# Banded attention heads: value products with the values stationary, and one run of scores per query tile

## The edit

The four heads are taken in the order 0, 2, 1, 3, so that two heads of different key-value heads follow one another. The values become stationary: 64 columns of them for one key-value head fill one half of the array's columns, and the transposed probabilities of 128 queries move. The two key-value heads write partitions 0 to 63 and 64 to 127 of the same bank, in alternating instructions. The result is the output transposed, so ScalarE copies it to memory and TensorE turns it back with two transposes. All four heads' probabilities are kept (`pT_a` with four slots), and all scores of the next tile stand in one run. The final scaling on VectorE (`finish`) is done one tile later.

```diff
-            for h in range(4):
-                add(("pT", l, "A", t, h), 6 + h % 2)
+            for i, h in enumerate(A_ORDER):            # A_ORDER = (0, 2, 1, 3)
+                add(("pT", l, "A", t, h), 6 + i % 2)
...
-    pT_a = sb(sa, "pT_a", [P, 2, 4, P])
+    pT_a = sb(sa, "pT_a", [P, 4, 4, P])
+    oT_a = sb(sa, "oT_a", [P, 2, P])
...
@@ TensorE
-            def values(t, h):
...
-                for j in range(n + 1):
-                    last = nc.tensor.matmul(psum[0:m, bank(o_key), h * HD:(h + 1) * HD], pT_a[:, h % 2, j, 0:m],
-                                            v_a[:, f + j - 1 if j else MT, v0:v0 + HD], start=j == 0, stop=j == n)
-                last.then_inc(a_pv if h < 3 else filled[bank(o_key)], 1)
+            def values(t):
...
+                for r in range(2):
+                    for kv in range(2):
+                        wait_read(pe, ("pT", l, g, t, 2 * kv + r))
+                    for j in range(n + 1):
+                        for kv in range(2):
+                            rs = slice(kv * HD, (kv + 1) * HD)
+                            last = nc.tensor.matmul(psum[rs, b, r * P:r * P + m], v_a[:, f + j - 1 if j else MT, rs],
+                                                    pT_a[:, 2 * kv + r, j, 0:m], start=j == 0, stop=j == n)
+                last.then_inc(a_pv, 1)
+
+            def values_turned(t):
+                m = rows(t)
+                b = bank(("o", l, g, t))
+                pe.wait_ge(a_pv_out, A_TILE[l, t])
+                for r in range(2):
+                    last = nc.tensor.transpose(psum[0:m, b, (2 + r) * P:(3 + r) * P], oT_a[:, r, 0:m], ident[:])
+                last.then_inc(filled[b], 1)
...
                     q_transposes(t + 1)
-                p_transposes(t, 0)
+                p_transposes(t, A_ORDER[0])
+                p_transposes(t, A_ORDER[1])
                 if t + 2 < n_q:
                     project(l, g, "q", t + 2)
                 if last:
                     project(l, "B0", "qk", (0, 0), 0)
-                p_transposes(t, 1)
-                scores(t + 1, 0)
-                values(t, 0)
-                p_transposes(t, 2)
-                values(t, 1)
+                p_transposes(t, A_ORDER[2])
+                p_transposes(t, A_ORDER[3])
+                if not last:
+                    scores(t + 1, 0)
+                    scores(t + 1, 1)
+                values(t)
                 if last:
                     project(l, "B0", "qk", (0, 0), 1)
                 else:
                     project(l, g, "g", t)
-                p_transposes(t, 3)
-                scores(t + 1, 1)
-                values(t, 2)
-                values(t, 3)
+                values_turned(t)
@@ ScalarE
+            def values_out(t):
+                m = rows(t)
+                act.wait_ge(a_pv, A_TILE[l, t])
+                if t:
+                    wait_filled(act, ("o", l, g, t - 1))
+                nc.scalar.copy(oT_a[:, :, 0:m], psum[:, bank(("o", l, g, t)), 0:2 * P]
+                               .rearrange("p (r c) -> p r c", r=2)[:, :, 0:m]).then_inc(a_pv_out, 1)
...
             for t in range(n_q):
-                if t + 1 < n_q:
+                last = t == n_q - 1
+                if not last:
                     q_hi(t + 1)
-                evac_probs(t, 0)
-                evac_probs(t, 1)
-                exps(t + 1, 0)
-                evac_probs(t, 2)
-                exps(t + 1, 1)
-                gate_in((l, g, "g", t))
-                evac_probs(t, 3)
+                else:
+                    gate_in((l, g, "g", t))
+                for h in A_ORDER:
+                    evac_probs(t, h)
+                exps(t + 1, A_ORDER[0])
+                exps(t + 1, A_ORDER[1])
+                values_out(t)
+                exps(t + 1, A_ORDER[2])
+                exps(t + 1, A_ORDER[3])
+                if not last:
+                    gate_in((l, g, "g", t))
                 sigmoid((l, g, "g", t))
-                exps(t + 1, 2)
-                exps(t + 1, 3)
@@ VectorE
             for t in range(n_q):
-                m, i = rows(t), t % 2
                 if t + 1 < n_q:
                     q_lo(t + 1)
+                if t:
+                    finish(t - 1)
                 if t + 2 < n_q:
                     q_rope(t + 2)
-                mask(t + 1, 0)
-                mask(t + 1, 1)
-                gate_bound((l, g, "g", t))
-                mask(t + 1, 2)
-                mask(t + 1, 3)
-                gate_out((l, g, "g", t))
...
+                for h in A_ORDER:
+                    mask(t + 1, h)
+                gate_bound((l, g, "g", t))
+            finish(n_q - 1)
```

More of the change, by code:

```diff
@@ L60 @@
 GE_SLOTS = 3
+A_ORDER = (0, 2, 1, 3)
 def rows(t):
@@ L375 @@
                 + [(l, t) for t in range(q_tiles(l))]])
-A_HEAD = numbered([(l, t, h) for l in range(DEPTH) for t in range(q_tiles(l)) for h in range(4)])
-A_PV = numbered([(l, t, h) for l in range(DEPTH) for t in range(q_tiles(l)) for h in range(3)])
+A_HEAD = numbered([(l, t, h) for l in range(DEPTH) for t in range(q_tiles(l)) for h in A_ORDER])
+A_TILE = numbered([(l, t) for l in range(DEPTH) for t in range(q_tiles(l))])
 A_KV = numbered([(l, t) for l in range(DEPTH) for t in range(TILES)])
@@ L597, in build @@
     a_pv = sem("a_pv")
+    a_pv_out = sem("a_pv_out")
     b_keys = sem("b_keys")
@@ L1050, in scores @@
             def scores(t, p):
-                if t >= n_q:
-                    return
                 f, n = window(t)
@@ L1078, in p_transposes @@
                 last.then_inc(filled[b], 1)
-            def values(t, h):
+            def values(t):
                 f, n = window(t)
                 m = rows(t)
[L1083 to L1087, removed]
-                for j in range(n + 1):
-                    last = nc.tensor.matmul(psum[0:m, bank(o_key), h * HD:(h + 1) * HD], pT_a[:, h % 2, j, 0:m],
-                                            v_a[:, f + j - 1 if j else MT, v0:v0 + HD], start=j == 0, stop=j == n)
-                last.then_inc(a_pv if h < 3 else filled[bank(o_key)], 1)
+                b = bank(("o", l, g, t))
+                wait_free(pe, ("o", l, g, t))
+                for r in range(2):
[9 more added lines that the diff above has]
+                m = rows(t)
+                b = bank(("o", l, g, t))
+                pe.wait_ge(a_pv_out, A_TILE[l, t])
+                for r in range(2):
+                    last = nc.tensor.transpose(psum[0:m, b, (2 + r) * P:(3 + r) * P], oT_a[:, r, 0:m], ident[:])
+                last.then_inc(filled[b], 1)
             for t in [*range(TILES), None]:
@@ L1439, in evac_probs @@
                 wait_filled(act, key)
[L1440 to L1444, removed]
+                if t:
+                    act.wait_ge(a_pv, A_TILE[l, t - 1])
+                src = psum[:, bank(key), :].rearrange("p (k c) -> p k c", k=4)
+                nc.scalar.copy(pT_a[:, h, 0:n + 1, 0:m], src[:, 0:n + 1, 0:m]).then_inc(released[bank(key)], 1)
+            def values_out(t):
+                m = rows(t)
+                act.wait_ge(a_pv, A_TILE[l, t])
+                if t:
                     wait_filled(act, ("o", l, g, t - 1))
-                src = psum[:, bank(key), :].rearrange("p (k c) -> p k c", k=4)
-                nc.scalar.copy(pT_a[:, h % 2, 0:n + 1, 0:m], src[:, 0:n + 1, 0:m]).then_inc(released[bank(key)], 1)
+                nc.scalar.copy(oT_a[:, :, 0:m], psum[:, bank(("o", l, g, t)), 0:2 * P]
+                               .rearrange("p (r c) -> p r c", r=2)[:, :, 0:m]).then_inc(a_pv_out, 1)
             for t in [*range(TILES), None]:
@@ L1915, in group_a, with finish @@
             gate_flush()
-            for h in range(4):
-                mask(0, h)
-            for t in range(n_q):
+            def finish(t):
                 m, i = rows(t), t % 2
[L1920 to L1923, removed]
-                mask(t + 1, 0)
-                mask(t + 1, 1)
-                gate_bound((l, g, "g", t))
-                mask(t + 1, 2)
-                mask(t + 1, 3)
                 gate_out((l, g, "g", t))
@@ L1938, in group_a @@
                     hs = slice(h * HD, (h + 1) * HD)
-                    ins = stt(y_stage[0:m, s, hs], psum[0:m, bank(key), hs], inv_sum[0:m, i, h:h + 1], g_a[0:m, i, hs],
-                              ALU.mult, ALU.mult)
+                    at = (2 + h % 2) * P + h // 2 * HD
+                    ins = stt(y_stage[0:m, s, hs], psum[0:m, bank(key), at:at + HD], inv_sum[0:m, i, h:h + 1],
+                              g_a[0:m, i, hs], ALU.mult, ALU.mult)
                 ins.then_inc(released[bank(key)], 1)
+            for h in A_ORDER:
+                mask(0, h)
+            for t in range(n_q):
+                if t + 1 < n_q:
+                    q_lo(t + 1)
+                if t:
+                    finish(t - 1)
+                if t + 2 < n_q:
+                    q_rope(t + 2)
+                for h in A_ORDER:
+                    mask(t + 1, h)
```

(2 more changed lines are left out.)

## What the kernel has to compute

```python
s_band = jnp.einsum('bnqhgd,bnkhd->bnhgqk', qb, k_band) * scale
s_meta = jnp.einsum('bnqhgd,bmhd->bnhgqm', qb, k_meta) * scale
s_band = jnp.where(ok, s_band, NEG)
p = jax.nn.softmax(jnp.concatenate([sink_logit, s_meta, s_band], axis=-1), axis=-1)
out = (jnp.einsum('bnhgqm,bmhd->bnqhgd', p[..., 1:1 + N_META], v_meta)
       + jnp.einsum('bnhgqk,bnkhd->bnqhgd', p[..., 1 + N_META:], v_band))
...
ya = out.reshape(bsz, lp, A_WIDTH) * jax.nn.silu(ga)
```

## Where the time went without the edit

| | |
|---|---|
| median of three executions (range) | 1836.66 us (1835.28 to 1837.43) |
| span of the profiled execution; the execution time nearest to it | 1837.6 us; 1837.43 us |
| busy: PE, DVE, ACT | 91%, 60%, 49% |
| group A's query tiles, first layer, 412 to 505 us | PE 92.84 of 93.00 us busy, DVE 51.22, ACT 52.56; granted clock 0.98 |
| group A's query tiles, second layer, 1341 to 1435 us | PE 91.97 of 94.00 us busy, DVE 45.51, ACT 48.86; granted clock 0.95 |
| value products (L1090): 496 matmuls, mean of one; its weight load | 279 ns; 193 ns |
| exponential of one head (L1430); of its sink (L1433) | mean 685 ns; 280 ns |

### One profiled run, no edit

How to read it: one execution, slowest core, us unless ns; L and a number is a source line. 1 busy time by engine, 2 the same in 40 slices (tenths; PEclk the granted TensorE clock), 3 DMA queues, 4 the chain that set the end, 5 groups by cost and what they waited for, 6 DMA issues and landing times.

```text
span 1837.6 us, 35266 instructions
## 1 busy us (share of the span) xinstructions
PE 1679.7 (91%) x13470; PEld 1555.7 (85%) x13470; DVE 1111.7 (60%) x2569; ACT 894.5 (49%) x2656; POOL 404.3 (22%) x390
## 2 busy tenths in 40 slices
PE   2898999999998999889999999999999999998896
PEld 2888898999997888668998988989898988886796
DVE  6476385435547787774265754853354477787627
ACT  4443544435525776674044345343355276677503
POOL 5331131111031011020454301311301111022044
PEclk9899999999999999999999999999998999999998
DMA  7110110110030101142113002001101201113312
GB/s 263 48 47 13 40 43 24 59 47 10 10 99 21 39 24 46 25 148 99 47 70 105 25 13 58 25 24 59 47 10 33 82 16 47 48 30 127 123 47 92
DMA packets 97848, 102.40 MB, mean 56 GB/s; under 512 B 7505, under 2 KB 87617, under 8 KB 97425
## 3 DMA queue, kind: packets, MB, share of 16 engines
q1 hardware_dynamic: 96720, 99.08, 16.8%
q10 hardware_dynamic: 960, 1.07, 0.2%
HBM read 70.43 MB, written 21.17 MB: 50 GB/s over the span
## 4 chain that ended last, share of the span: by engine, by line
PE 71%; DVE 15%; ACT 7%; POOL 3%; issue 2%; DMA 2%; SPq 0%; DVEq 0%; ACTq 0%
PE psum L896 46%; PE psum L1036 4%; PE psum L971 4%; PE psum L1090 3%; PE psum L1202 3%; ACT p_b L1517 3%; DVE p_b L2019 3%; DVE row_max L2005 3%; PE psum L1186 2%; PE psum L1076 2%; PE psum L943 1%; POOL w_lo L861 1%; ACT aT_b L1527 1%; PE psum L1019 1%; PE psum L1014 1%
## 5 line engine op out<-in xcount | busy, mean ns | idle before, releaser
L896 PE MATMUL psum<-w_hi,hT_hi 128*128 128x256 f32 x1824 | 528.8, 290 | 6.2 <-POOL w_lo L861 4.4
L896 PE MATMUL psum<-w_hi,hT_lo 128*128 128x256 f32 x1824 | 516.5, 283 | 0.0
L896 PE MATMUL psum<-w_lo,hT_hi 128*128 128x256 f32 x1824 | 516.2, 283 | 0.0
L857 POOL CAST w_hi<-w_raw 128x512 fp32r<-128x512 f32 (+1 forms) x168 | 108.7, 647 | 1289.2 <-DMA w_raw<-in_w_in 801.6
L896 PEld LDWEIGHTS psum<-w_hi,hT_hi 128*128 128x128 f32 x1824 | 347.4, 190 | 14.4 <-POOL w_lo L861 5.3
L896 PEld LDWEIGHTS psum<-w_hi,hT_lo 128*128 128x128 f32 x1824 | 347.4, 190 | 0.0
L896 PEld LDWEIGHTS psum<-w_lo,hT_hi 128*128 128x128 f32 x1824 | 347.2, 190 | 0.0
L896 PE MATMUL psum<-hT_hi,w_hi 128*128 128x346 f32 (+1 forms) x672 | 227.1, 338 | 9.5 <-DVE hT_lo L1644 9.3
L861 POOL TENSOR_TENSOR w_lo<-w_raw,w_hi 128x512 fp32r<-128x512 f32 (+1 forms) x168 | 213.4, 1270 | 24.8 <-DVE neg_max L2006 12.8
L896 PE MATMUL psum<-hT_hi,w_lo 128*128 128x346 f32 (+1 forms) x672 | 218.3, 325 | 0.0
L896 PE MATMUL psum<-hT_lo,w_hi 128*128 128x346 f32 (+1 forms) x672 | 218.0, 324 | 0.0
(11 more groups left out here) (173 smaller groups left out, 2648.9 us busy)
## 6 DMA issues: line engine op xcount, KB each, us to landing
w_raw<-in_w_in SPq DMA_DIRECT2D x72, 256.0 KB, 3.6
w_raw<-in_w_in SPq DMA_DIRECT2D x28, 512.0 KB, 4.6
h_dram<-hbuf SPq DMA_DIRECT2D x16, 512.0 KB, 2.6
w_raw<-in_w_out SPq DMA_DIRECT2D x16, 512.0 KB, 4.2
hbuf<-h_dram SPq DMA_DIRECT2D x16, 512.0 KB, 5.4
qk_b<-y_dram SPq DMA_DIRECT2D x16, 512.0 KB, 3.3
y_dram<-y_stage SPq DMA_DIRECT2D x96, 64.0 KB, 1.6
qk_t<-rot SPq DMA_DIRECT2D x56, 86.5 KB, 2.2
```

Source lines behind the costliest of these rows:

```text
L857: pool.tensor_copy(hi, raw).then_inc(w_hi_done, 1)
L896: last = nc.tensor.matmul(out_ap, lhs[a](k), rhs[b](k), start=k == 0 and a + b == 0, stop=k == KT - 1 and b == 1)
```

## Measured

Slower: a run takes 0.74% more time than it did.

The changed kernel took 1849.9 us in the median of four executions (1849.07 to 1852.86); the kernel before took 1836.47 us beside it. The ratio is 1.0074 with a 95% interval of 1.0057 to 1.0091: slower by 13.4 us.

The account below looks back on a forecast made before the run. TensorE was taken to bound the kernel: less work, but a new 2.1 us wait made middle tiles 14.0 us. Cases of +2 us (halves overlap) and +23 us (not), weighed together, gave +6 us: 1842 us, range 1816 to 1866.

Parts of the forecast that it names:

- TensorE is never idle, so its work counts.: Group A's query tiles: TensorE always busy, a middle tile 13.64 us; its work falls to about 12.0 us per tile.
- Value products from 3.7 to about 1.85 us per tile: 32 value instructions per tile: halved if both column halves work at once and 64 columns load in half the time.
- The wait of 2.1 us in a middle tile: Second transposes need bank 7: released after 8.7 us, TensorE there after 6.6 us, so a tile takes 14.0 us.
- The sum, +6 us: Whole kernel: expected change of +6 us, weighing the cases of overlapping and non-overlapping column halves together.
- a case of +2 us: Whole kernel, middle case: column halves overlap, middle tiles grow by 0.35 us, last tiles give some back; +2 us.
- one of +23 us: Halves do not overlap: value products stay at 3.7 us, the gate comes later, a tile takes about 15.4 us.
- 1842 us: Whole kernel: the predicted time, with a range of 1816 to 1866 us.
- thirteen tiles at 0.35 us: Middle tiles: each 0.35 us longer than before, +5 us over thirteen of them.
- about 2 us per layer: Last tiles of each layer: without the wait for bank 7, they give back about 2 us each.
- The way to the other side, 1815 us: ScalarE copies queries earlier, the wait vanishes, fifteen tiles gain 1.5 us each; faster by over 0.2% had chance 0.30.

## Review

### Why the direction and the mechanism were right, and the sum too small

The kernel became slower because of one wait. TensorE's second transposes of probabilities use the bank in which the next tile's transposed queries stand until VectorE has subtracted them. Before, a query projection of 2.9 us lay between the two and covered the wait in all but two tiles; the change took it away. TensorE idled 33.8 us in 15 such waits, against 3.7 us in 2 before. With only that head's probabilities moved to a free bank, the changed kernel took 1808.7 us: 41.2 us less than the 1849.9 us as changed, and 29.2 us less than the 1837.9 us of the kernel before. That is the main cause, and it was larger than all that the change saved.

Point by point:

- **"TensorE is never idle, so its work counts."** Right for the middle tiles, not for the last tile but one of each layer, where the kernel before already waited 1.63 and 2.02 us for the same release; behind the second its clock fell to 0.53. With the bank moved, a middle tile fell from 13.64 to 11.89 us (12.0 forecast), and the kernel with it.
- **Value products from 3.7 to about 1.85 us per tile, as the two column halves work at once and 64 columns load in half the time.** Right in size, 3.68 to 1.90 us, and the first reason is the one that the traces bear out. With the two halves no longer in alternation the same 32 instructions took 2.50 us and the kernel 1818.6 us in its one execution, 9.9 us more. There, instructions of one half started 0.11 us apart, as before the change, and 0.055 us apart only around the places where one half meets the other. The narrower load showed no gain in pace of its own, and its record fell from 192 to 137 ns, not to half. The Trainium skill, "TensorEngine Tiling (Array Packing)", section Theoretical Speedup, puts two column halves at up to a factor of 2; the traces agree with 3.68 / 1.90 = 1.94.
- **The wait of 2.1 us in a middle tile, from four masks, an exponential, the gate, and copy and subtraction.** Right: 2.02 us, and a tile of 14.1 us against 14.0 forecast. Moving the query projection behind the second transposes in the kernel before, and nothing else, brought the same 2.02 us.
- **The sum, +6 us.** This step failed; 13.4 us were measured. The 6 us weighed a case of +2 us (the halves overlap) with one of +23 us (they do not). The first came true, so the miss is 11 us and not 7, and that 1842 us lay as near as it did owes something to a case that did not happen. The +2 was also added up wrongly: thirteen tiles at 0.35 us less about 2 us per layer is about +1. Three terms were missing or mis-sized. First, the clock: it was taken as unchanged, but behind some of the waits a projection ran partly at 1.2 GHz (0.64 granted) and took 4.46 instead of 2.9 us. This happened in four of eleven middle tiles, which took 15.65 to 15.97 us instead of about 14.1. In the kernel before with the reordering alone, tiles at 17.37 us carried this cost, and the time rose by 50 us with 30.1 us more of waits. Second, the first tile of a layer waited 3.5 and 3.2 us, not 2, and took 2.8 and 3.7 us longer than before. Third, the last tiles were to give back about 2 us per layer and gave back 0.5 and 5.9. In the first layer the last but one still waited 1.74 us for the queries (1.63 before), and 0.9 us more for a copy of probabilities and for the gate; in the second layer the kernel before had the low clock in this place and the changed one had not. The first layer adds up to +2.8 for the first tile, +4.7 for six middle ones, one of them with the low clock, and -0.5 for the last two: 7.0 us. The second adds up to +3.7, +7.5 for five middle ones, three of them with the low clock, and -5.9: 5.3 us.
- **The way to the other side, 1815 us, if the wait vanished.** It did not, but where the wait was taken away the kernel went there: 1808.7 us with the bank, 1817.2 us with the query projection put back between the transposes.

The two layers make about 12 us and the spans of the two profiled executions differ by 10.2, so the rest of the kernel was about 2 us shorter; where is not shown. The medians differ by 13.4 us. Why the clock fell behind some waits of 2.0 us and not behind others is open.

### What to carry to other kernels

When steps of an engine are reordered, list for each bank or buffer who frees it, and check what lay between its two uses: the work that was moved away may have been what hid the release. Price an idle stretch on TensorE by more than its length, since the clock may fall behind it. A faster product and a worse order can come in one change, and the net time hides both; moving one buffer separates them at the cost of one line.

### What the runs showed of the hardware

- Idle stretches of 2 us in a stream of matmuls were followed by a lower clock, but not each time. In the changed kernel seven of eleven middle tiles kept 2.4 GHz; in the kernel before with the reordering alone, the clock fell to 0.62 and 0.64 granted behind two successive waits, and to 0.89 on average from 405 to 535 us (0.99 before). 30.1 us more of waits cost 50 us there. In the changed kernel, taking away its 33.8 us of waits for this bank gave back 41 us, although two waits of 1.6 us for a copy came in their place.
- Weights of 64 columns with 128 moving columns ran at 0.059 us per instruction (1.90 / 32) when neighbours used different halves. Inside a run of one half they started 0.11 us apart, the same as 128-column weights with 64 moving columns (0.115 us). Runs of eight instructions per half came to 0.078 us on average, since the halves overlapped where the runs meet. A weight-load record fell from 192 to 137 ns.
- A wait of at most 0.3 us per tile came with a tile 0.66 us longer (12.55 against 11.89 us). All of it lay between the starts of the transposes around the wait and those before the projection: a broken stream of matmuls cost more than the idle time that the profile gives.
